# Two segments on one set of q and k weight tiles, tap diagonals in H, gate weights loaded first

### What is the reference?

```python
def hybrid_mixer(x, w_in, b_gate, w_conv, hn_g, w_pool, pool_scale, w_out):
    u = x @ w_in                                   # columns: q 512, k 512, v 512, gates 8, o 512, p 512
    qk = silu(causal_conv(u[..., OFF_Q:OFF_V], w_conv))   # 4 taps per channel
    q, k = ...                                     # 4 heads x 128
    v, i_pre, f_pre = ...
    h = mlstm_chunkwise(q, k, v, i_pre, f_pre)     # recurrent over chunks
    y_m = sigmoid(u[..., OFF_O:OFF_P]) * head_norm(h) * hn_g
    y_p = multiscale_pool(u[..., OFF_P:D_IN], w_pool, pool_scale)
    return concatenate([y_m, y_p]) @ w_out

def reference(x, ...):
    for l in range(4):
        x = layer_norm(ALPHA * x + hybrid_mixer(x, ...), ln1_g[l], ln1_b[l])
        x = layer_norm(ALPHA * x + square(relu(x @ w_ff1[l])) @ w_ff2[l], ln2_g[l], ln2_b[l])
    return x
```

### Which lines change?

The second segment no longer loads q and k tiles. Its eight `proj` and `conv` steps stand in the first segment's chunk phase, two `proj` and up to two `conv` in each chunk, and read the first segment's tiles, which stay longer. Its q and k are stored in the upper half of H (an MLP tile that is not yet in use). The diagonals of the first two segments are built once, also in H, four of them before the first gate step. The second segment's gate, gate chain and output gates stand among the first segment's `outp` steps. The gate weights are the first load on the GpSimd queue, the constants are made between the first and second weight tile, and the poolings of the first segment stand one step later. `DVE_FROM` now counts segments (4) instead of layers (1), with the same meaning. The first MLP block's writes to H wait for the second segment's last `conv`, and writes to H's upper half for its last `oo`.

```diff
-DVE_FROM = 1
+DVE_FROM = 4
-M_AT = (15.0, 20.0, 32.0, 38.0, 26.0)
+M_AT = (17.5, 25.0, 39.0, 46.0, 32.0)
 def mixer_stream(l, s):
-    first = (l, s) == (0, 0)
-    add(("gate", 0), ("o", 0), ("o", 1), ("o", 2), ("o", 3), ("proj", 0), ("proj", 1), ("gt0", 0))
-    for t in range(8):
...
+    first, second = (l, s) == (0, 0), (l, s) == (0, 1)
+    if not second:
+        add(("gate", 0), ("o", 0), ("o", 1), ("o", 2), ("o", 3), ("proj", 0), ("proj", 1), ("gt0", 0))
+        for t in range(8):
+            if 0 < t < 7:
+                add(("proj", t + 1))
+            conv(t)
+            if t in GT_AT:
+                add(("gt%d" % (GT_AT.index(t) + 1), 0))
+            if first and t % 2 == 1:
+                add(("pool", t // 2))
+                if t > 1:
+                    add(("pmap", t // 2 - 1))
     add(("ktr", 0), ("v", 0), ("s", 0))
-    if not first:
-        add(("pool", 0))
+    add(("pmap", 3) if first else ("pool", 0))
     for c in range(4):
...
         add(("hn", c))
-        if not first:
+        if first:
+            for t in (2 * c, 2 * c + 1):
+                add(("proj", t), s=1)
+                if t:
+                    conv(t - 1, s=1)
+        else:
             add(("pmap", c))
-    add(("outp", 0), ("outp", 1), ("outp", 2), ("ht", 3))
-    add(*(("outp", c) for c in range(3, 8)))
+    if first:
+        conv(7, s=1)
+        add(("gate", 0), s=1)
+    add(("outp", 0), ("outp", 1), ("outp", 2), ("ht", 3), ("outp", 3))
+    if first:
+        add(("gt0", 0), s=1)
+    add(("outp", 4))
+    for c in (5, 6, 7):
+        if first:
+            add(("gt%d" % (c - 4), 0), s=1)
+        add(("outp", c))
+    if first:
+        add(("o", 0), ("o", 1), ("o", 2), ("o", 3), s=1)
     return w
...
+def m_order():
+    out = []
+    for g in range(4 * NSEG):
+        out += [(g, n) for n in ("o", "q", "k", "v", "p", "wo0", "wo1") if not (g == 1 and n in ("q", "k"))]
+    return out
...
+def m_last(x):
+    if x.kind == "proj":
+        return x.i in (3, 7) and (x.l, x.s) != (0, 0)
+    return (x.kind in TILE and x.i == 3) or (x.kind == "outp" and x.i in (3, 7))
 def m_slot(i):
-        return (("m", 0), ("m", 1), ("f", 0), ("f", 2), ("f", 1))[i]
+        return (("m", 0), ("m", 1), ("f", 2), ("f", 1), ("f", 0))[i]
...
+        def qk(l, s):
+            if (l, s) == (0, 1):
+                return H[:, 0:4, SEG:2 * SEG], H[:, 4:8, SEG:2 * SEG]
+            return QT[:, :, :], KT[:, :, :]
+        def dg_of(g, t):
+            return H[:, t, 0:SEG].rearrange("p (a c) -> p a c", c=128) if g < 2 else DG[t % 2]
...
+            fill_gw(0)
             fill_m(0)
-            fill_gw(0)
-            fill_m(1)
-            fill_wp(0)
...
             q.wait_ge(consts_made, 22)
+            fill_m(1)
+            fill_wp(0)
+            for nm in (4, 2, 3):
+                fill_m(nm)
...
+                if kind == "gate" and g == 0:
+                    q.wait_ge(params_made, 3)
+                    for t in range(4):
+                        make_dg(0, t)
...
                     else:
-                        q.wait_ge(params_made, 1)
+                        done(q, "conv", 0, 1, 7)
+                    if p:
+                        done(q, "oo", 0, 1, 3)
                     h = H[:, j, p:p + 512]
                     e.activation(out=h, in_=ps[:, :], func=AF.Relu).then_inc(act_hr, 1)
```

More of the change, by code:

```diff
@@ L56, in mixer_stream, with add, conv @@
     w = []
-    def add(*kinds):
+    def add(*kinds, s=s):
         for kind, i in kinds:
             w.append(Want(kind, l, s, i, -1))
-    first = (l, s) == (0, 0)
-    add(("gate", 0), ("o", 0), ("o", 1), ("o", 2), ("o", 3), ("proj", 0), ("proj", 1), ("gt0", 0))
-    for t in range(8):
[L65 to L68, removed]
-        else:
[L70 to L76, removed]
+    def conv(t, s=s):
+        if l * 4 + s < DVE_FROM:
+            add(("conv", t), s=s)
+        else:
+            add(("dconv", t), ("silu", t), s=s)
+    first, second = (l, s) == (0, 0), (l, s) == (0, 1)
[11 more added lines that the diff above has]
+                    add(("pmap", t // 2 - 1))
     add(("ktr", 0), ("v", 0), ("s", 0))
-    if not first:
-        add(("pool", 0))
+    add(("pmap", 3) if first else ("pool", 0))
     for c in range(4):
@@ L143, in parts @@
     if k == "gate":
-        return [("ACT", 0.67, ["PE"], 1), ("SP", 8.5, ["ACT"], 0)]
+        return [("ACT", 0.67, ["PE"], 1), ("SP", 8.5, ["ACT"], 0)] + ([("POOL", 9.8, [], 0)] if (l, s) == (0, 0) else [])
     if k == "o":
@@ L158, in parts @@
         return [("ACT", 0.7, ["PE"], 1)]
-    if k == "proj" and l >= DVE_FROM:
+    if k == "proj" and l * 4 + s >= DVE_FROM:
         last = [("dconv", l, s, i - 2, "DVE")] if i >= 2 else []
@@ L166, in parts @@
     if k == "proj":
-        return [("POOL", 2.9, [("conv", l, s, i - 2, "PE")] if i >= 2 else [], 0),
+        return [("POOL", 2.9 if l * 4 + s > 1 or ((l, s) == (0, 0) and i < 4) else 0.4, [("conv", l, s, i - 2, "PE")] if i >= 2 else [], 0),
                 ("ACT", 0.6, ["PE"] + ([("conv", l, s, i - 2, "PE")] if i >= 2 else []), 1), ("POOL", 0.25, ["ACT"], 0)]
@@ L218, in needs @@
     if k == "conv":
-        return [("proj", l, s, i, "ACT"), ("proj", l, s, i, "DG")]
+        dg = {0: ("gate", 0, 0, 0, "POOL") if i < 4 else ("proj", 0, 0, i - 4, "POOL"), 1: ("proj", 0, 0, 3, "POOL")}
+        return [("proj", l, s, i, "ACT"), dg.get(l * 4 + s, ("proj", l, s, i, "DG"))]
     if k in ("ktr", "s"):
-        return [("conv" if l < DVE_FROM else "silu", l, s, 7, "ACT")]
+        return [("conv" if l * 4 + s < DVE_FROM else "silu", l, s, 7, "ACT")]
     if k == "oo":
@@ L238, in needs, with m_tile @@
     return []
-M_LAST = (("o", 3), ("proj", 3), ("proj", 7), ("pool", 3), ("v", 3), ("outp", 3), ("outp", 7))
-M_FIRST = {("o", 0): 0, ("proj", 0): 1, ("proj", 4): 2, ("v", 0): 3, ("pool", 0): 4, ("outp", 0): 5, ("outp", 4): 6}
+TILE = {"o": "o", "v": "v", "pool": "p"}
+def m_order():
[3 more added lines that the diff above has]
+    return out
+M_AT_OF = {t: i for i, t in enumerate(m_order())}
+def m_tile(x):
+    if x.kind == "proj":
+        name = "q" if x.i < 4 else "k"
+    elif x.kind == "outp":
+        name = "wo%d" % (x.i // 4)
+    else:
+        name = TILE.get(x.kind)
+    g = x.l * NSEG + x.s
+    if name is None:
+        return None
+    return M_AT_OF[(0 if g == 1 and name in ("q", "k") else g, name)]
+def m_last(x):
+    if x.kind == "proj":
+        return x.i in (3, 7) and (x.l, x.s) != (0, 0)
+    return (x.kind in TILE and x.i == 3) or (x.kind == "outp" and x.i in (3, 7))
 def x_at(x):
@@ L262, in m_next @@
 def m_next(x):
-    return "f" if (x.l, x.s) == (0, 0) and (x.kind, x.i) in (("proj", 7), ("v", 3), ("pool", 3)) else "m"
+    return "f" if m_tile(x) in (2, 3, 4) else "m"
 def f_last(x, segs):
@@ L330, in start_of @@
             t = max([t] + [bank_free[bk] + SEM for bk in banks_of(n, x)])
-            if (x.kind, x.i) in M_FIRST:
-                wi = (x.l * 4 + x.s) * 7 + M_FIRST[(x.kind, x.i)]
+            wi = m_tile(x)
+            if wi is not None:
                 if wi >= len(landed["m"]):
@@ L338, in start_of @@
                 if wi == len(blks) * 16 - 1:
-                    wi, ring = len(order) * 7, "m"
+                    wi, ring = len(M_AT_OF), "m"
                 if wi >= len(landed[ring]):
@@ L390, in schedule @@
             end[key + ("PE",)] = free["PE"]
-            if (x.kind, x.i) in M_LAST:
+            if m_last(x):
                 free["DMA"] = max(free["DMA"], free["PE"]) + DMA_US
@@ L616, in build, with dg_made @@
         dve_ffn = sem("dve_ffn")
-        MI = {"o": 0, "q": 1, "k": 2, "v": 3, "p": 4, "wo0": 5, "wo1": 6}
+        M_TILES = 7 * L * NSEG - 2
         MCOL = {"q": 0, "k": 512, "v": 1024, "o": 1544, "p": 2056}
+        def qk(l, s):
[4 more added lines that the diff above has]
+            return H[:, t, 0:SEG].rearrange("p (a c) -> p a c", c=128) if g < 2 else DG[t % 2]
+        def dg_made(g, t):
+            return (t + 1, 8)[g] if g < 2 else (g - 1) * 8 + t + 1
         def gate_v(l, s, k):
@@ L641, in uq_read @@
             pl, ps_ = (l, s) if i >= 2 else prior(l, s)
-            if pl < DVE_FROM:
+            if pl * 4 + ps_ < DVE_FROM:
                 done(q, "conv", pl, ps_, (i - 2) % 8)
             else:
-                q.wait_ge(dve_cv, 3 * ((pl * 4 + ps_) * 8 + (i - 2) % 8 - 32 * DVE_FROM) + 3)
+                q.wait_ge(dve_cv, 3 * ((pl * 4 + ps_) * 8 + (i - 2) % 8 - 8 * DVE_FROM) + 3)
         def prior(l, s):
@@ L660, in m_tiles @@
         def m_tiles():
[L661 to L666, removed]
+            for g, n in m_order()[:M_TILES]:
+                l = g // NSEG
+                if n in MCOL:
+                    yield w_in_d[l][:, MCOL[n]:MCOL[n] + 512].rearrange("(k p) n -> p k n", p=128)
+                else:
+                    i = int(n[2])
+                    yield w_out_d[l][:, i * 512:(i + 1) * 512].rearrange("(k p) n -> p k n", p=128)
         def pool_program():
```

(69 more changed lines are left out.)

14 lines of the change are left out of this document (7 added, 7 removed).

### What did one profiled run look like?

How to read it: one execution, slowest core, us unless ns; L and a number is a source line. 1 busy time by engine, 2 the same in 40 slices (tenths; PEclk the granted TensorE clock), 3 DMA queues, 4 the chain that set the end, 5 groups by cost and what they waited for, 6 DMA issues and landing times.

```text
span 2888.7 us, 48197 instructions; the slowest of 8 cores (2872.9 to 2888.7 us)
## 1 busy us (share of the span) xinstructions
PE 2801.5 (97%) x14770; PEld 1334.6 (46%) x14770; DVE 1849.1 (64%) x4174; ACT 1245.3 (43%) x2012; POOL 591.1 (20%) x1058
## 2 busy tenths in 40 slices
PE   6799999999999999999999999999999999999997
PEld 2444444444444444444444444444444444444443
DVE  2646564676666776767666776667766676667436
ACT  4444535363523645245452554425444254533111
POOL 4343314211111121211211121111111111111000
PEclk9999999999999999999999999999999999999999
DMA  9869898976666765755757566666666566566642
GB/s 205 111 87 155 122 138 131 142 120 95 97 97 103 111 95 88 107 92 98 108 84 113 89 100 100 97 107 97 92 104 98 100 95 105 89 103 107 113 73 73
DMA packets 283505, 306.28 MB, mean 106 GB/s; under 512 B 12120, under 2 KB 274936, under 8 KB 283256
## 3 DMA queue, kind: packets, MB, share of 16 engines
q0 software_dynamic: 272512, 269.04, 63.3%
q1 hardware_dynamic: 10496, 34.09, 4.2%
q10 hardware_dynamic: 248, 0.08, 0.0%
HBM read 563.56 MB, written 8.65 MB: 198 GB/s over the span
## 4 chain that ended last, share of the span: by engine, by line
PE 89%; DMA 5%; DVE 2%; issue 2%; ACT 1%; POOL 0%; another core or an unknown queue 0%; DVEq 0%; ACTq 0%; POOLq 0%; SPq 0%
PE PS L999 29%; PE PS L1009 29%; PE PS L895 14%; PE PS L982 7%; PE PS L937 3%; DMA MR<-w_in 3%; PE PS L991 2%; DMA FR<-w_ff 1%; PE PS L879 1%; DMA GW<-w_in 1%; PE PS L925 1%; PE PS L918 0%; PE PS L965 0%; PE PS L955 0%; PE PS L956 0%
## 5 line engine op out<-in xcount | busy, mean ns | idle before, releaser
L999 PE MATMUL PS<-XB,FR 128*128 128x512 bf16 x4096 | 919.0, 379 | 2.2 <-DMA FR<-w_ff 2.1
L1009 PE MATMUL PS<-FR,H 128*128 128x512 bf16 x4032 | 909.4, 380 | 6.7 <-DVE H L1377 2.8
L999 PEld LDWEIGHTS PS<-XB,FR 128*128 128x128 bf16 x4096 | 396.6, 98 | 464.8 <-issue 6.8
L1009 PEld LDWEIGHTS PS<-FR,H 128*128 128x128 bf16 x4032 | 389.4, 98 | 459.9 <-issue 15.3
L1149 ACT ACTIVATE H<-PS 128x512 bf16<-128x512 f32 x512 | 294.5, 595 | 465.4 <-PE PS L999 465.1
L895 PE MATMUL PS<-XB,MR 128*128 128x512 bf16 x1984 | 465.2, 383 | 10.6 <-DMA MR<-w_in 10.2
L1377 DVE TENSOR_TENSOR H<-H 128x512 bf16<-128x512 bf16 x388 | 165.0, 426 | 382.3 <-ACT H L1149 376.4
L1390 DVE TENSOR_TENSOR XF<-XF,PS 128x512 f32<-128x512 f32 x384 | 256.2, 684 | 139.9 <-PE PS L1009 139.0
L895 PEld LDWEIGHTS PS<-XB,MR 128*128 128x128 bf16 x1984 | 187.6, 98 | 225.2 <-issue 22.7
L1037 ACT ACTIVATE XH<-XF 128x1024 bf16<-128x1024 f32 x112 | 118.5, 1058 | 340.4 <-DVE XF L1371 339.7
L676 POOL DMA_DIRECT2D FR<-w_ff x143 | 129.2, 904 | 597.5 <-PE PS L999 293.2
(11 more groups left out here) (145 smaller groups left out, 2808.8 us busy)
## 6 DMA issues: line engine op xcount, KB each, us to landing
FR<-w_ff POOLq DMA_DIRECT2D x143, 1024.0 KB, 10.5
MR<-w_in POOLq DMA_DIRECT2D x77, 1024.0 KB, 10.2
MR<-w_out POOLq DMA_DIRECT2D x32, 1024.0 KB, 10.8
XF<-x SPq DMA_DIRECT2D x16, 512.0 KB, 16.1
LNG<-ln_g SPq DMA_DIRECT2D x16, 512.0 KB, 6.4
LNB<-ln_b SPq DMA_DIRECT2D x16, 512.0 KB, 8.1
y<-XF SPq DMA_DIRECT2D x16, 512.0 KB, 3.1
FR<-w_in POOLq DMA_DIRECT2D x3, 1024.0 KB, 50.7
```

Source lines behind the costliest of these rows:

```text
L999: ins = e.matmul(ps[:, :], lhsT=W[:, k, (j % 4) * 128:(j % 4 + 1) * 128], rhs=XB[:, k, tok], start=k == 0, stop=k == 7)
L1009: ins = e.matmul(ps[:, :], lhsT=H[:, j, p:p + 128], rhs=W[:, j, :], start=j == 0, stop=j == 7)
```

### How fast was the old version?

| what | value |
|---|---|
| time, median of 3 runs | 2890.18 us (2887.84 to 2892.83) |
| the profiled execution's own time | 2890.5 us |
| span in its profile | 2888.7 us (cores 2872.9 to 2888.7) |
| TensorE matmuls busy | 2801.5 us, 97% of the span |
| VectorE, ScalarE, GpSimd busy | 1849.1, 1245.3, 591.1 us |
| chain that ended last: TensorE, DMA, VectorE | 89%, 5%, 2% |
| DMA moved | 306.28 MB |
| granted TensorE clock, mean of each core | 0.992 to 0.994 |

### What was expected?

TensorE was taken to bound the kernel nearly everywhere, 2801.5 of 2888.7 us, leaving gains only before about 159 us. The terms 7 + 3 + 2 + 3 - 2 = 13 us gave 2877 us, 8 times in 10 between 2864 and 2890.

### What happened to the run time?

Slower: a run takes 0.66% more time than it did.

The kernel became slower: ratio to the kernel before 1.0066, 95% interval [1.0043, 1.0088], about 19 us at 2890 us. Measured again beside the experiments the ratio was 1.0035 [1.0013, 1.0058]. The profiled execution took 2907.69 us, its span 2906.7 us. All ratios leave out executions in which one die's cores ran for long at a lowered clock, and because shorter stretches of it remain in many others, spans are also compared over the cores at full clock alone, those with a mean clock of 0.988 or more.

What follows compares the result with a forecast made beforehand.

Steps and rivals of the forecast that it cites:

- everything behind the first MLP step: From about 159 us on: TensorE bounds the kernel there, so the change can only win before it; no term in the sum.
- The work put into the chunk phase: First segment, 82.5 to 107.6 us: 20.8 us of moved projections and convolutions cover 7 of 9 us of TensorE idle time.
- about 3 us of clock: Chunk phase and the stretches after it: steadier work gives back about 3 us of 6.8 us lost to slow clock.
- The gate weights first: Chain's first 20 us: loading them first brings the gate forward, 3 us kept, as later weight tiles come at DMA queue rate.
- The second segment's first tile: Second segment's start: of an 11.14 us wait in the chain only 3.2 us of TensorE idling count; 2 us won.
- the layer norm's lost cover: First segment's layer norm: the work taken away had covered it, and the remaining chunk phase leans on VectorE; 2 us lost.
- The rival of the prediction: Idle time only moves from 82-107 us to behind 120 us, plus a second w_out tile wait: 2895 us; slower had chance 0.09.

### Why was the prediction wrong?

Forecast were 2877 us and a gain of 13 us; measured was a loss of 10 to 19 us (ratios 1.0035 and 1.0066 in two measurements), 13.7 us by the median span of those cores that kept full clock. "Lost" is below what TensorE loses to waits and to slow clock together, the time less its work at full clock.

The main cause is late weight tiles in the second MLP block, some 200 us behind the place that the forecast looked at. That block lost 22.5 us where it had lost 11.1, and TensorE waited there 12.9 us on average for weight tiles where it had waited under 0.1. This goes with the sharing: with the second segment's tiles, projections and gates back in their old places and the rest of the change kept, the block lost 10.6 us, the tile waits were 0.1 us, and the cores were 3.0 us behind those of the kernel before instead of 13.7 (ratio 1.0005 [0.9978, 1.0032]). A second cause is the new start, which by the start of the first segment's chunk phase had lost 5 us instead of winning 3; to mend its late k tile alone brought the time back as well (ratio 1.0000 [0.9975, 1.0024]).

- **The step that failed with the largest part: everything behind the first MLP step was put at nothing.** The prediction's reason was that TensorE bounds the kernel there, so the change can win or lose only before about 159 us. But the change moves the second segment's mixer forward, and later segments follow: in the second MLP block twelve loads of mixer tiles of 1 MB are issued in place of nine (nine also without the sharing), its TensorE work is 218 us instead of 194, and its MLP work is the same, 110 us. With the block's MLP tiles loaded by half it lost 14.6 us, no wait for an MLP tile was left, and the cores were 4.3 us behind instead of 13.7; the kernel before with the same half tiles lost 5.6 us there and gained nothing in span (+0.3 us). So the tiles' transfer is what TensorE waits for. What makes up all of the other 9 us between the blocks is open. The loss is not tied to the chunk phase: with half of the moved work taken out of it, but the tiles still shared, the block lost 19.6 us. Nor did the order at the block's border decide it: an output projection moved there took away a tile wait of 5.7 us and brought one of 7.7 us for a layer norm.
- **The work put into the chunk phase: 7 of its 9 us of idle time, and about 3 us of clock.** Here the price was too high. The stretch became 45.0 us long with 7.1 us idle on the slowest core, and over the cores it lost 9.6 us where it had lost 12.8: 3.2 us were won, the better clock there (1.00 for 0.93) included. Part of the reason is shown: the moved convolutions need their projection emptied by ScalarE, which works in the order of its program. In the changed kernel's chain of waits a normalisation of the chunk (`HN`) runs on ScalarE up to 97.27 us, right behind it at 97.58 the projection is emptied (`UQ`), and the convolution follows at 98.34; TensorE waited 4.2 us in four such places. With half of the moved work there the stretch lost 7.7 us and no such wait is listed. That emptying on another engine would remove them was not tried. The clock gave nothing back in sum: by window length times missing share, the measure of the forecast, the stretches from the chunk phase to the first MLP step lost 8.6 us where they had lost 6.8.
- **The gate weights first, of which 3 us were kept.** The sign was wrong. The gate began at 15 us in place of 20, and 4.6 us less were lost up to it, but 9.7 us more between it and the chunk phase. The gate's result releases the x loads of the other segments. They were issued from 25.5 us on in place of 32.4 and shared the DMA engines with the k tile, which was first used at 62.3 us in place of 56.9. With those x loads held until k had landed, k was used at 42.4 us, the loss between gate and chunk phase was 18.5 us in place of 28.3, and the kernel took the time of the one before. The weight tiles' own loads were also issued 2.3 us later; what that costs no run separates. The prediction said that the tiles come at the rate of the DMA queues and did not ask what the earlier gate triggers.
- **The second segment's first tile, 2 us won, and the layer norm's lost cover, 2 us back.** Both happened, at other sizes, and two waits that were not in the sum came with them. The tile waited for was o, which the second segment still loads: TensorE had waited 3.2 us for it and now waits 2.3 us for the v tile; it had waited 1.0 us for the layer norm and now waits 5.7. The second segment's gate chain, which now stands among the output projections, made that stretch lose 7.2 us where it lost 3.5, while the stretch behind it no longer has the gate chain's waits and loses 11.1 us as it lost 10.9.
- **What the layer norm's stretch could have held.** With four of the moved projections and five convolutions put behind the output projection, 11.3 us of work on tiles that are already there, the stretch to the first MLP step lost 0.4 us and TensorE was busy 21.01 of 21.3 us at clock 1.00. That kernel took 0.9970 [0.9948, 0.9992] of the time before; its cores at full clock are 2.1 us ahead of the kernel before, 16 us ahead of the changed one. This is the largest gain found. It does not explain the loss, for the kernel before lost 10.9 us in that stretch too.

The rival of the prediction, idle time that only moves from the chunk phase to behind 120 us, described the first segment well: the chunk phase, the output projections and the stretch behind them lost 27.9 us together where they had lost 27.2, and the forecast had wanted 10 us from them. That its 2895 us lie near the measured time is luck, since the loss came from the second MLP block and from the k tile, which it does not name.

### What carries over to other kernels?

Idle time inside a chain of dependent steps is not filled by its sum: ask which engine's queue the moved work enters, here ScalarE's, behind the chain's own steps. Work whose tiles are already there is worth most where TensorE otherwise waits; here half of the moved work behind the output projection won 11 us in that stretch. A transfer that is brought forward also brings forward those that its consumer releases, and they share the DMA engines with loads that are needed sooner. And a change at the start moves the work of all later stretches: count which loads fall into each of them before and after, also where TensorE is busy nearly all the time.

### What did the runs show of the hardware?

- The x loads are issued by SyncE's queue and the weight tiles by GpSimd's, and they slowed each other: with twelve loads of 512 KB released at 26 us the k tile was first used at 62.3 us, with them held back at 42.4 us. The Trainium skill, "DMA: Bandwidth & Descriptors", section "Issuing engines are not separate DMA queues", says that transfers started by the different engines run on the same 16 DMA engines and interleave; these two numbers agree.
- The clock's price after a wait is seen on one group: behind 12.7 us without work the first eight `proj` matmuls with k took 3.57 us, eight of the same kind later 1.73 us, a factor of 2.06, the two levels of 1.2 and 2.4 GHz. In the 24.5 us behind the output projection, with TensorE busy 16.15 us and waits of up to 4.1 us, the granted clock was 0.72 on average.
